# A two-block transformer kernel on one core: the rotary half exchange of the second block by four transfers inside SBUF in place of two matmuls

## What was changed

The sync engine, which issues the weight loads, now also issues four transfers per rotated unit, from `qk` to `t2`, each of 32 partitions by 4 x 256 float32. They stand after the load of slot 2 of the next unit and wait for the normed queries and keys (`y2_made`). The two matmuls with the table `swap` into PSUM are gone; VectorE's multiplication by the sines reads `t2` in place of PSUM and waits for the transfers. The sync engine's loops over layers and units are written out, so that its addresses are constants.

```diff
--- before.py
+++ after.py
@@ -307,7 +307,7 @@
         ln2_made = sem("ln2_made")
         rstd2_made = sem("rstd2_made")
         y2_made = sem("y2_made")
-        rot2_made = sem("rot2_made")
+        halves_swapped = sem("halves_swapped")
         t2_made = sem("t2_made")
         qk_made = sem("qk_made")
         s_made = sem("s_made")
@@ -477,17 +477,28 @@
 
             sp.wait_ge(slot_done, B2.n)
             sp.dma_start(wf_raw[:].rearrange("p a b -> p (a b)"), wf).then_inc(wf_in, 16)
-            with sp.Fori(0, 2) as layer:
-                with sp.Fori(0, UNITS) as u:
+
+            def swap_halves(layer, u):
+
+                if unit_kind(u)[2]:
+                    sp.wait_ge(y2_made, before(u, ROTATED) + 1 + PER_LAYER[ROTATED] * layer)
+                    for a in range(4):
+                        sp.dma_start(t2[32 * a:32 * a + 32, :, :],
+                                     qk[32 * (a ^ 1):32 * (a ^ 1) + 32, :, :]).then_inc(halves_swapped, 16)
+
+            for layer in range(2):
+                for u in range(UNITS):
                     for part in range(2):
                         for i in range(4):
-                            src = w2[:, bass.ds(KD * layer + 8 * (i // 2), 8),
-                                     bass.ds(MIX * (2 * part + i % 2) + 256 * u, 256)]
-                            load(B2.n + 4 * part + i, 2 * u + LT * layer, src, 8, 256)
+                            k0, c0 = KD * layer + 8 * (i // 2), MIX * (2 * part + i % 2) + 256 * u
+                            load(B2.n + 4 * part + i, 2 * u + LT * layer, w2[:, k0:k0 + 8, c0:c0 + 256], 8, 256)
+                            if u > 0 and part == 0 and i == 2:
+                                swap_halves(layer, u - 1)
                 with sp.Fori(0, 4) as r:
                     for i in range(4):
-                        src = wo2[:, bass.ds(KD * layer + 8 * (i // 2), 8), bass.ds(512 * r + 256 * (i % 2), 256)]
-                        load(B2.n + 8 * UNITS + i, r + LT * layer, src, 8, 256)
+                        k0 = KD * layer + 8 * (i // 2)
+                        load(B2.n + 8 * UNITS + i, r + LT * layer,
+                             wo2[:, k0:k0 + 8, bass.ds(512 * r + 256 * (i % 2), 256)], 8, 256)
             end = after(B2, 2 * LT)
 
             sp.wait_ge(pair_free[0], end.p[0])
@@ -793,14 +804,6 @@
                                            t1[:, 2 * x:2 * x + 2, :].rearrange("p a t -> p (a t)"), start=True, stop=True)
                         mm.then_inc(ss2_made, 1)
 
-                def rotate(u):
-                    if unit_kind(u)[2]:
-                        pe.wait_ge(y2_made, before(u, ROTATED) + 1 + PER_LAYER[ROTATED] * layer)
-                        for x in range(2):
-                            mm = pe.matmul(ps[:, 6 + x, :], tb("swap"),
-                                           qk[:, 2 * x:2 * x + 2, :].rearrange("p a t -> p (a t)"), start=True, stop=True)
-                        mm.then_inc(rot2_made, 1)
-
                 rl = LT * layer
                 sum_squares(N_B2, 8, SEQ, sym=layer)
                 for u in range(UNITS):
@@ -844,7 +847,7 @@
                         else:
                             turn_forget()
                         head_squares(u)
-                    behind = {0: behind_first, 2: lambda u=u: rotate(u)}
+                    behind = {0: behind_first}
                     if u == 0:
                         behind[1] = sum_forget
                     turn(after(place, 1), rl, rl, 8, xh2, xl2, SEQ, behind=behind, values=True)
@@ -1872,9 +1875,8 @@
                     lo(n + 7, rl, W8)
                     lo(n + 8, rl, W8)
                     if rotated:
-                        dve.wait_ge(rot2_made, 1 + rd)
-                        dve.tensor_tensor(t2[:], ps[:, 6:8, :].rearrange("p b (a t) -> p (b a) t", a=2),
-                                          sin4, ALU.mult).then_inc(t2_made, 1)
+                        dve.wait_ge(halves_swapped, 64 * (1 + rd))
+                        dve.tensor_tensor(t2[:], t2[:], sin4, ALU.mult).then_inc(t2_made, 1)
                         dve.wait_ge(t2_made, 2 + 2 * rd)
                         dve.tensor_tensor(qk[:], t1[:], t2[:], ALU.add).then_inc(qk_made, 1)
                     lo(n + 9, rl, W8)
```

## The computation

```python
def apply_rope_2(t, cos, sin):
    t1, t2 = t[..., :HALF_DIM], t[..., HALF_DIM:]
    return jnp.concatenate([t1 * cos - t2 * sin, t2 * cos + t1 * sin], axis=-1)

def second_block(x, norm_gain, w_in, q_norm_gain, k_norm_gain, forget_bias, w_out):
    bsz, seq, _ = x.shape
    cos, sin = rope_tables(seq)
    for layer in range(DEPTH):                       # 2 layers
        h = rms_norm_2(x, norm_gain[layer])
        proj = jnp.einsum('bsd,dc->bsc', h, w_in[layer].astype(jnp.float32))
        ...
        o_a = dilated_attention(apply_rope_2(head_rms_norm(q[0], qn[0]), cos, sin),
                                apply_rope_2(head_rms_norm(k[0], kn[0]), cos, sin), v[0])
        o_b = stick_breaking_attention(q[1], k[1], v[1])
        o_c = moba_attention(apply_rope_2(head_rms_norm(q[2], qn[1]), cos, sin),
                             apply_rope_2(head_rms_norm(k[2], kn[1]), cos, sin), v[2])
        o_d = forgetting_attention(head_rms_norm(q[3], qn[2]), head_rms_norm(k[3], kn[2]), v[3], log_f)
        y = jnp.stack([o_a, o_b, o_c, o_d], axis=1)
        y = y.transpose(0, 3, 1, 2, 4).reshape(bsz, seq, MIX_WIDTH)
        y = y * jax.nn.silu(gate)
        x = x + jnp.einsum('bsc,cd->bsd', y, w_out[layer].astype(jnp.float32)).astype(x.dtype)
    return x
```

## Where the time went without the edit

| | |
|---|---|
| median of 3 runs | 3325.7 us |
| the profiled execution: its own time / its span | 3326.41 us / 3324.8 us |
| TensorE matmul busy | 3229.4 us (97%) |
| VectorE busy | 1803.8 us (54%) |
| ScalarE busy | 1519.1 us (46%) |
| granted TensorE clock, mean | 0.99 |
| chain that ended last, by engine | PE 89%, ACT 4%, DVE 4%, issue 2% |
| main DMA queue | 544.21 MB, 52.5% of 16 engines |

### Its profile

The page is one execution under the profiler, slowest core; times in us unless marked ns, Lnnn a source line. Parts: engine busy times, 40 slices in busy tenths (PEclk is TensorE's granted clock), DMA queues, the critical chain, the costliest instruction groups (busy, mean ns, idle before and its releaser), DMA issues.

```text
span 3324.8 us, 61345 instructions
## 1 busy us (share of the span) xinstructions
PE 3229.4 (97%) x26222; PEld 3164.6 (95%) x26222; DVE 1803.8 (54%) x1616; ACT 1519.1 (46%) x1577; POOL 0.2 (0%) x4
## 2 busy tenths in 40 slices
PE   7999999999999999999999999979999998999998
PEld 7899999999999999999999999979999998999988
DVE  5664554444544476765554555455565555556554
ACT  5554533333333366653333333345555544545553
POOL 0000000000000000000000000000000000000000
PEclk9999999999999999999999999989999999999999
DMA  5235555655556455455565556635555544555543
GB/s 186 87 91 165 172 171 176 197 168 164 172 173 202 150 177 174 158 187 189 188 205 166 185 184 198 191 112 152 156 162 153 155 154 144 151 160 156 160 152 127
DMA packets 532017, 546.33 MB, mean 164 GB/s; under 512 B 8224, under 2 KB 530720, under 8 KB 530720
## 3 DMA queue, kind: packets, MB, share of 16 engines
q1 hardware_dynamic: 531872, 544.21, 52.5%
HBM read 542.08 MB, written 2.10 MB: 164 GB/s over the span
## 4 chain that ended last, share of the span: by engine, by line
PE 89%; ACT 4%; DVE 4%; issue 2%; DMA 0%; SPq 0%; DVEq 0%; ACTq 0%
PE ps L518 81%; ACT w_hi L870 2%; DVE w_lo L1301 1%; PE ps L792 1%; PE ps L603 1%; PE ps L596 1%; PE ps L622 1%; PE ps L775 1%; PE ps L784 1%; PE ps L623 1%; PE ps L800 0%; PE ps L700 0%; DVE x_lo L1322 0%; DMA raw<-mla_w_in_dram 0%; DVE xn L1326 0%
## 5 line engine op out<-in xcount | busy, mean ns | idle before, releaser
L1301 DVE TENSOR_TENSOR w_lo<-raw,w_hi 128x2048 fp32r<-128x2048 f32 (+2 forms) x504 | 1172.0, 2326 | 1317.5 <-ACT w_hi L870 1316.7
L518 PE MATMUL ps<-x_hi,w_hi 128*128 128x256 f32 (+1 forms) x6032 | 1720.7, 285 | 53.2 <-DVE w_lo L1301 16.5
L518 PE MATMUL ps<-x_lo,w_hi 128*128 128x256 f32 (+1 forms) x6032 | 1708.8, 283 | 0.0
L518 PE MATMUL ps<-x_hi,w_lo 128*128 128x256 f32 (+1 forms) x6032 | 1703.7, 282 | 0.0
L870 ACT ACTIVATE w_hi<-raw 128x2048 fp32r<-128x2048 f32 (+2 forms) x504 | 977.8, 1941 | 1189.8 <-PE ps L518 1137.8
L518 PEld LDWEIGHTS ps<-x_hi,w_hi 128*128 128x128 f32 x6032 | 1140.1, 189 | 70.4 <-issue 30.8
L518 PEld LDWEIGHTS ps<-x_lo,w_hi 128*128 128x128 f32 x6032 | 1137.9, 189 | 4.9 <-issue 4.8
L518 PEld LDWEIGHTS ps<-x_hi,w_lo 128*128 128x128 f32 x6032 | 1138.4, 189 | 0.0
L518 PE MATMUL ps<-hid_hi,w_hi 128*128 128x272 f32 (+1 forms) x1408 | 400.9, 285 | 2.6 <-DVE sil L1551 2.6
L518 PE MATMUL ps<-hid_hi,w_lo 128*128 128x272 f32 (+1 forms) x1408 | 401.0, 285 | 0.0
L518 PE MATMUL ps<-hid_lo,w_hi 128*128 128x272 f32 (+1 forms) x1408 | 399.4, 284 | 0.0
(11 more groups left out here) (266 smaller groups left out, 2144.4 us busy)
## 6 DMA issues: line engine op xcount, KB each, us to landing
raw<-ffn_w_gu_dram SPq DMA_DIRECT2D x176, 1024.0 KB, 5.0
raw<-w_in_dram SPq DMA_DIRECT2D x128, 1024.0 KB, 5.5
raw<-ffn_w_down_dram SPq DMA_DIRECT2D x64, 1408.0 KB, 6.5
raw<-w_out_dram SPq DMA_DIRECT2D x32, 1024.0 KB, 5.4
raw<-lru_w_in_dram SPq DMA_DIRECT2D x24, 1024.0 KB, 5.5
raw<-mla_w_o_dram SPq DMA_DIRECT2D x16, 1024.0 KB, 5.4
raw<-lru_w_o_dram SPq DMA_DIRECT2D x16, 1024.0 KB, 5.3
raw<-lru_y_gates_dram SPq DMA_DIRECT2D x8, 1280.0 KB, 5.5
```

Of the source, the lines that this page charges most:

```text
L518: mm = pe.matmul(out, l, r, start=first and k == 0 and i == 0, stop=last and k == kn - 1 and i == 2)
L1301: dve.tensor_tensor(w_lo[:, n % 2, 0:width], raw[:, n % RAW, 0:width], w_hi[:, n % 2, 0:width].bitcast(F32), ALU.subtract).then_inc(lo_mad ...
```

## A guess before measuring

TensorE was taken to bound the kernel at the change; of 13.8 us removed, VectorE lets at most 5.3 us be kept, about 4.5 us after restarts, so 3325.7 us becomes 3321.2 us, range 3315.5 to 3327.5.

## On the chip

Change in run time: -0.16%.

The changed kernel takes 3320.56 us (median of 20 executions, 3316.61 to 3324.48); the kernel before takes 3325.72 us (20 executions, 3323.73 to 3327.37). The ratio is 0.9984, 95% interval 0.9977 to 0.9991: 5.2 us less, where 13.8 us of TensorE's chain were taken away (two matmuls in each of 8 rotated units, 1.72 us per unit).

What follows compares the result with a forecast made beforehand.

Steps and rivals of the forecast that it cites:

- The removed work: Exchange matmuls between seventh and eighth slot of each rotated unit: 1.72 us, 8 times, 13.8 us of TensorE work goes.
- the kept part: At the scores of each rotated unit: VectorE's sum caps the gain at 0.66 of 1.72 us, 8 x 0.66 = 5.3 us.
- TensorE's restart: At the scores, behind the new wait for VectorE: may take 0.1 us per rotated unit, leaving about 4.5 us.
- The transfers: Four 128 KB transfers per rotated unit should not show: 8.4 us one after another, within 8.5 us, and should overlap.
- The rival: Slow transfers, 11 us or more, delay the scores some 1.9 us per unit: about 3341 us; slower by over 0.2%: 0.09.
- The sine product from SBUF: VectorE's sine product in each rotated unit should take the same 1.2 us reading SBUF.

## Review

### Why the gain was 5.2 us and not 13.8

**The removed work.** The prediction took 1.72 us of TensorE's chain per rotated unit, 8 times, as what the change removes, and held that most of it could not be kept: about 4.5 us would remain, 3321.2 us in all. Both were right. TensorE's busy time fell by 14.1 us and the kernel's time by 5.2 us (3325.72 to 3320.56 us, ratio 0.9984, interval 0.9977 to 0.9991).

**The main cause: a floor under the scores.** The scores need both the eighth slot's matmuls to be over, on TensorE, and the rotated queries and keys, from VectorE. VectorE makes these behind the `lo` of the next unit's first slot, and that `lo` waits for ScalarE's `hi`, which waits for the end of the seventh slot. From that end to the scores this side path takes 6.7 us: 1.9 for `hi`, 2.2 for `lo`, 1.2 each for sine product and sum, and the rest in handovers. TensorE's own path, the two matmuls and the eighth slot, took 1.72 + 5.62 = 7.34 us before the change and 5.62 us after it. The longer of the two counts, so 7.34 became 6.71 us, and TensorE now waits 1.07 us in each of the 8 units. The prediction put the kept part at 0.66 us per unit; it is 0.63. It allowed 0.1 us for TensorE's restart behind the new wait, which no row of the kernel before showed; the first four score matmuls take 0.50 us in place of 0.43. From the seventh slot's end to the scores' end it was 2294.24 - 2285.29 = 8.95 us, and is 2291.28 - 2282.88 = 8.40 us. That is 0.55 us per unit, 4.4 us for eight, inside what the interval of the ratio allows (3.0 to 7.6 us).

**Shown from three sides.** With VectorE's sine product and sum moved ahead of that `lo`, the changed kernel took 3312.0 us: the wait was gone, and 13.7 us were gained in all (ratio 0.9958, interval 0.9943 to 0.9973), about the whole 13.8. With a matmul of the size of one of the two put back it took 3319.63 us, and the way from the seventh slot's end to the scores stayed 6.71 us: 6.7 us of TensorE work cost nothing. With the loops of the sync engine written out and nothing else, the kernel before took 3325.68 us, so no part of the gain comes from there.

A stretch of the traces shows the same without the scatter of whole executions. It goes from small matmuls in rotated unit 0 of layer 0 to the first `x_lo` of that layer's output projection and holds all four rotated units of the layer. Its ends by the chain, first the kernel before, then the changed one (start us, us, what):

```profile
2269.74 0.98 PE ps L826 x8
...
2668.72 0.70 DVE x_lo L1338
```

```profile
2267.32 0.98 PE ps L829 x8
...
2664.22 0.70 DVE x_lo L1341
```

| kernel | this stretch | less than before, per rotated unit |
|---|---|---|
| before | 398.98 us | |
| before, loops written out | 398.98 us | 0.00 us |
| changed | 396.90 us | 0.52 us |
| changed, without the transfers | 396.86 us | 0.53 us |
| changed, one matmul put back | 396.88 us | 0.53 us |
| changed, sine product and sum ahead of `lo` | 392.30 us | 1.67 us |

The granted clock of the stretch is 1.00 in all six. Eight units of 0.52 us are 4.2 us. The other 1.0 us of the measured 5.2 lies within the interval of the ratio. The clock elsewhere in the kernel, told in the last section, may have a part in it; that is not shown.

**The transfers.** The prediction said that they would not show, with a bound of 8.4 us for four one after another, in a window of 8.5 us, and expected them to overlap. That was right: they overlap, and all four have landed about 4.3 us after the normed queries and keys are there, half the bound. Without them the kernel took 3320.82 us against 3320.56 us with them. The rival, transfers of 11 us or more behind a 1 MB load and a time of 3341 us, did not come about. The Trainium skill, "DMA: Bandwidth & Descriptors", section "Rules for kernel authors", advises to issue a transfer early, compute, and wait on its semaphore late. The trace of the changed kernel agrees: in unit 0 they are issued from 2278.63 us on and used only at 2287.06, and VectorE never stands idle for them.

**The sine product from SBUF.** The prediction said that it would keep its 1.2 us; it takes 1.22 us from PSUM and 1.22 us from SBUF.

**Where the single profile says too much.** The spans of the two profiled executions differ by 3324.8 - 3318.0 = 6.8 us, more than the change gives. 2.4 us of it were gained before the first exchange of the second block (the same small matmuls of its first unit start at 2269.74 us before and at 2267.32 us now), where both kernels run the same instructions on the computing engines. From there to the end it is 4.4 us. That this is close to 8 x 0.55 us is in part luck. The four rotated units of layer 0 give 2.1 us. The next stretch, the output projection of layer 0 and the units of layer 1, gives 3.6 us (548.10 to 544.50): 2.1 by its units, and 1.5 because one slot ran at the full clock in the changed kernel and not in the kernel before (5.90 and 7.43 us). The last one, from the output projection of layer 1 to the end, takes 1.3 us more than before (107.98 to 109.28), again by the clock; the last section shows it.

### What to carry to other kernels

Before work is taken off the busiest engine, look for what else the next step waits for, and how long before the step that is ready: here the second input of the scores was ready 0.66 us before they started, and that slack, not the 1.72 us of removed work, was the gain per unit. Such slack can be read from the profile of before, as the distance between the end of the other input's last producer and the start of the consumer, once it is clear that this producer hangs on something upstream of the removed work. When the gain is capped, look at the fixed order of the engine that sets the cap; here the order of VectorE's steps was worth 8.6 us, more than the change itself. It was worth that only with the matmuls gone: in the kernel before, TensorE did not wait at the scores, so there the other order should give nothing (not run). And where a gain is as small as the scatter of executions, compare one stretch that holds the changed steps and has the same granted clock in both traces.

### What the runs showed of the hardware

The spread of single executions grew: 3323.73 to 3327.37 us before, 3316.61 to 3324.48 us after. The traces show one source of steps of 1.5 us. The first slot of the output projection of each layer comes behind about 5 us in which TensorE stands still. In layer 0 of the kernel before it took 7.43 us, in layer 1 5.90 us; in the changed kernel it was the other way round. Layer 1 by the chain, first the kernel before, then the changed one (start us, us, what):

```profile
3217.56 5.90 PE ps L518 x48
```

```profile
3209.47 7.44 PE ps L529 x48
```

Granted clock in the same two stretches, in the same order (start and end us, length, busy us and instructions of PE, PEld, DVE, ACT and POOL, PEclk, DMA share, GB/s):

```profile
3217.60:3223.50 5.90, 5.90 (x50) 5.90 (x51) 5.83 (x8) 2.32 (x6) 0.00 (x0) 1.00 0.58 181
```

```profile
3209.50:3217.00 7.50, 7.50 (x51) 7.50 (x52) 7.43 (x9) 2.38 (x6) 0.00 (x0) 0.77 0.45 140
```

The same 48 matmuls behind the same stop ran at the full clock (2.4 GHz) in one execution, and in another partly at the lower level (1.2 GHz), a mean of 0.77. The Trainium skill, "TensorE: Matmul & The Clock Gate", section "What's actually happening", says that the throttled state is the default and that activity releases it. The traces agree as to when it happens, behind a stop, but the same stop is not followed by it every time. It happens the same way in the kernel's first 60 us, where two slots together took 13.76 us in the profiled execution of the kernel before and 12.24 us in that of the changed one; that is 1.5 of the 2.4 us by which the changed kernel's trace is ahead before the first exchange. The new waits of 1.07 us did not lower it: the slots behind them run at their usual pace (four in 22.80 us, as before in 22.79).

The traces show where much of the spread arises. From the first `x_lo` of layer 1's output projection to the end all kernels run the same instructions. With one matmul put back this took 106.20 us, and without the transfers 106.11 us, both at a mean granted clock of 0.98; these are traces of short executions (3316.63 and 3317.5 us). In the changed kernel's trace (3319.76 us) it took 109.28 us at 0.94, and in that of the kernel before (3326.41 us) 107.98 us at 0.95. So up to 3.2 us of the spread arise there, and they go with the clock. The whole executions say the same: of the changed kernel's 20, the two with a mean granted clock of 0.992 took 3316.61 and 3318.22 us, the three with 0.989 took 3322.34 to 3324.48 us. Of the 27 executions of the kernel before that ran beside the experiments none has more than 0.991, and none took less than 3323.93 us. Why the clock stays up behind these stops more often with the matmuls gone (the spread is there without the transfers too, 3316.61 to 3322.89 us, and not with the loops alone, 3324.77 to 3327.73 us) stays open.
